# Opening a streaming encoder step by quarters of the features, with the core's branch behind it

## The chip, the cores and the metric

The kernel runs on the 8 cores of one Trainium2 chip. The time is the device time of the slowest core, in microseconds, from one launch; all cores start together and exchange nothing. Work is dealt by hand: each core owns 2 to 7 tiles of 128 tokens, and core 0 also has the sample group.

## The reference, cut to what matters

```python
mod = silu(c) @ w_ada + b_ada
shift, scale, gate = split(mod, 3)
h = rmsnorm(x, norm_g) * (1.0 + scale) + shift      # x: 4096 x 1024
rq, rk, rv, rg, aq, ak, av, ag = split(h @ w_in)     # one input projection
r_out = head_norm(retention(rope(rq), rope(rk), rv)) * silu(rg)
a_out = sliding_window_attention(aq, ak, av, sink) * silu(ag)
x = x + gate * (concat(r_out, a_out) @ w_out)
y = rmsnorm(x, final_g)
```

All is float32. `c` is one vector for the prompt and one for the sample group. No product with `w_in` can be right before `shift` and `scale` are known for the features that it sums over; both need all 1024 rows of their columns of `w_ada`, 8 MB in all.

## The kernel before, in words

A tile is 128 tokens. A dense product is one tile times one block of 512 columns of `w_in` or `w_out` (`rk`, `rv`, `kv` with 256, `aq`, `rq`, `rg`, `ag`, `o0`, `o1`); float32 accuracy comes from splitting both sides into a rounded high part (`hh`, `wh`) and a low part (`hl`, `wl`) and adding three passes (high by high, high by low, low by high), each of 8 matmuls over the features: 24 matmuls in one bank of PSUM. A step "D" is the first half of a product, "E" the second half and what empties it.

`Plan` deals the steps of every core into one list, `steps`; each engine walks the list and issues its share of each step, so the list is the order on every engine. Kinds that matter here: A (one 1 MB piece of `w_ada`: 128 of its rows, all 2048 columns of shift and scale, times `silu(c)`, L1171), M (copy the sum out of PSUM, L930, turn it by four transposes, L1161, add bias and gain, L936 and L939), S (load x by rows, sum of squares on ScalarE, L785, mean and power on GpSimd), V (spread 1/rms by a matmul, L1183, and scale the tile's x on VectorE, L924), P (scale and shift, round to `hh`), L (`hl`), W and Wl (round a quarter of a weight block to `wh`, L807, and subtract, L961, `wl`), U (state of the tiles ahead of the core's own). A tile ahead of the core's own (prefix tile) has only `rk` and `rv`.

SyncE issues all transfers in one queue, in order. Ahead of everything it issues the tables, x of tile 0 (by rows and by columns), the eight pieces of `w_ada`, `rk` in two halves, x of tile 1 and `rv` in two halves. Then each engine reads the core's number (`on_each_core`, L459) and finds its own leaf through three compares; the leaf of core 0 stands first and is reached without a jump, core 7's is reached by three jumps. The first instructions of every leaf are the same steps A, S, V, M, W, P.

Core 0 has no prefix and owns seven tiles and the sample group, in groups of up to three tiles; its first six products are `rk`, `rv` of tile 0, then of 1 and 2. Between products stand the retention steps: rotation of k (L910, L912, L916), transpose of k (kT, L1161), decayed v (VD, L1018), update of the state (upd, L1263 on TensorE and L1027 on VectorE). At the very end SyncE issues the two stores of the last tile, waits for all stores, and jumps from the leaf to the common end (L468).

## Time and profile before

| | us |
|---|---|
| median of 3 runs | 567.61 |
| lowest and highest | 566.18, 567.69 |
| the profiled execution | 566.17 |
| its span on core 0, the slowest | 564.4 |
| its span on core 7, core 5, core 3 | 557.9, 554.6, 541.7 |
| TensorE busy on core 0 | 513.3 (91%) |
| VectorE, ScalarE busy on core 0 | 337.2 (60%), 233.8 (41%) |

The span runs from the first to the last instruction of a core; 1.8 us of the profiled execution lie outside it. Busy shares are of the span. TensorE is idle for nearly all of the first 40 us.

### The profile page before, as it was taken

To read this page: it belongs to the slowest core of one execution; us is meant where nothing else is said; L and a number is where in the kernel's file an instruction comes from. 1 tells how busy PE (TensorE), PEld (TensorE's weight loads), DVE (VectorE), ACT (ScalarE), POOL (GpSimd) and SP (SyncE) were. 2 spreads that over 40 slices of the span, in tenths; PEclk is the share of its full clock that TensorE was granted. 3 is DMA by queue.
4 is the path that set the end of the run, shared out by engine and by line. 5 is a ranking of instruction groups with operands and counts; after the bars stand their busy time and mean duration, and the time that the engine had idled before them with its cause. 6 is when DMAs were issued, how large, how long until landed. Compare 5 with 4: busy or idle time off the path is not lost.

```text
span 564.4 us, 7642 instructions; the slowest of 8 cores (516.2 to 564.4 us)
## 1 busy us (share of the span) xinstructions
PE 513.3 (91%) x2820; PEld 419.2 (74%) x2820; DVE 337.2 (60%) x543; ACT 233.8 (41%) x465; POOL 32.1 (6%) x68
## 2 busy tenths in 40 slices
PE   1648988899999989999999999999999999799992
PEld 0015866777888868888897788887888887688882
DVE  0038455356686767766344677776666556777862
ACT  1036553427343459441153734345343253654411
POOL 1002100000000110010000000001001000000200
PEclk9968899799999999999999999999999999999998
DMA  7997379752422254453434122225344664324321
GB/s 214 343 341 257 109 257 296 258 226 80 161 75 77 74 172 170 154 199 111 150 144 155 56 93 77 94 73 159 119 141 151 194 228 161 132 93 150 111 113 25
DMA packets 21453, 87.39 MB, mean 155 GB/s; under 512 B 2296, under 2 KB 8448, under 8 KB 14240
## 3 DMA queue, kind: packets, MB, share of 16 engines
q1 hardware_dynamic: 21408, 86.82, 45.5%
q8 instruction: 25, 0.41, 0.3%
q14 instruction: 20, 0.16, 0.1%
HBM read 82.54 MB, written 4.33 MB: 154 GB/s over the span
## 4 chain that ended last, share of the span: by engine, by line
PE 75%; DMA 7%; ACT 6%; DVE 4%; issue 4%; POOL 2%; SPq 1%; DVEq 0%; ACTq 0%; POOLq 0%
PE bank L1227 29%; PE bank L1217 27%; DMA stage<-in_w_blocks 7%; PE bank L1161 5%; PE bank L1343 5%; PE bank L1326 3%; ACT x_t L795 2%; PE bank L1276 1%; PE bank L1287 1%; ACT p_sb L853 1%; PE bank L1288 1%; ACT wh L807 1%; PE bank L1263 1%; SPq L578 1%; PE bank L1236 1%
## 5 line engine op out<-in xcount | busy, mean ns | idle before, releaser
L961 DVE TENSOR_TENSOR wl<-stage,wh 128x1024 fp32r<-128x1024 f32 (+1 forms) x104 | 117.9, 1158 | 51.3 <-ACT wh L807 51.3
L807 ACT ACTIVATE wh<-stage 128x1024 fp32r<-128x1024 f32 (+1 forms) x104 | 100.2, 1003 | 68.3 <-DMA stage<-in_w_blocks 41.7
L1217 PE MATMUL bank<-wh,hh 128*128 128x512 f32 (+1 forms) x448 | 110.5, 389 | 5.3 <-ACT hh L801 3.6
L1227 PE MATMUL bank<-wh,hl 128*128 128x512 f32 (+1 forms) x448 | 106.3, 380 | 0.0
L1217 PEld LDWEIGHTS bank<-wh,hh 128*128 128x128 f32 x448 | 78.7, 191 | 23.7 <-issue 4.2
L1227 PEld LDWEIGHTS bank<-wh,hl 128*128 128x128 f32 x448 | 82.1, 193 | 16.3
L1227 PE MATMUL bank<-wl,hh 128*128 128x512 f32 (+1 forms) x224 | 61.5, 397 | 0.0
L1217 PE MATMUL bank<-wl,hh 128*128 128x512 f32 (+1 forms) x224 | 57.6, 379 | 0.0
L853 ACT ACTIVATE p_sb<-p_sb,small 128x256 f32<-128x256 f32 x64 | 31.6, 496 | 43.8 <-DVE small L1099 43.8
L1217 PEld LDWEIGHTS bank<-wl,hh 128*128 128x128 f32 x224 | 41.0, 191 | 8.1
L1227 PEld LDWEIGHTS bank<-wl,hh 128*128 128x128 f32 x224 | 38.5, 192 | 6.1 <-issue 0.7
L1217 PE MATMUL bank<-wh,y_t 128*128 128x512 f32 x128 | 32.2, 394 | 0.0
L1227 PE MATMUL bank<-wh,y_t 128*128 128x512 f32 x128 | 31.7, 390 | 0.0
L1087 DVE TENSOR_TENSOR p_sb<-bank,mask 128x512 f32<-128x512 f32 x32 | 19.9, 683 | 16.7 <-PE bank L1326 15.9
L1343 PEld LDWEIGHTS bank<-av_row,p_t 128*128 128x128 f32 x240 | 28.5, 192 | 0.5
L1343 PE MATMUL bank<-av_row,p_t 128*128 128x64 f32 x240 | 28.8, 273 | 0.0
L1227 PEld LDWEIGHTS bank<-wh,y_t 128*128 128x128 f32 x128 | 24.0, 188 | 5.2
L1217 PEld LDWEIGHTS bank<-wh,y_t 128*128 128x128 f32 x128 | 23.7, 188 | 4.8
L924 DVE TENSOR_TENSOR x_t<-x_t,bank 128x1024 f32<-128x1024 f32 x8 | 9.7, 1216 | 26.9 <-PE bank L1183 26.9
L832 ACT ACTIVATE gates<-bank 128x512 f32<-128x512 f32 x16 | 9.5, 595 | 38.3 <-PE bank L1227 34.7
L878 ACT ACTIVATE q_row<-rx 128x512 f32<-128x512 f32 x16 | 10.1, 631 | 34.5 <-DVE rx L1008 30.7
L795 ACT ACTIVATE x_t<-x_t,small 128x128 f32<-128x128 f32 x56 | 22.4, 484 | 4.1 <-DVE x_t L924 4.1
(125 smaller groups left out, 602.5 us busy)
## 6 DMA issues: line engine op xcount, KB each, us to landing
stage<-in_w_blocks SPq DMA_DIRECT2D x46, 1024.0 KB, 5.1
x_t<-in_x_cols SPq DMA_DIRECT2D x8, 512.0 KB, 4.2
late_rows<-in_w_ada SPq DMA_DIRECT2D x4, 1024.0 KB, 8.2
rx<-in_x_rows SPq DMA_DIRECT2D x8, 512.0 KB, 5.2
x_row<-in_x_rows SPq DMA_DIRECT2D x7, 512.0 KB, 4.9
out_y_own<-rx SPq DMA_DIRECT2D x7, 512.0 KB, 4.4
ret<-in_w_ada SPq DMA_DIRECT2D x3, 1024.0 KB, 12.6
stage<-in_w_kv SPq DMA_DIRECT2D x6, 512.0 KB, 4.5
```

Of the source, the lines that this page charges most:

```text
L795: last = A(x_t[:, m % 2, k], x_t[:, m % 2, k], ACT.Identity, bias=h_shift[:, k, c:c + 1], scale=h_scale[:, k, c:c + 1])
L807: A(weight_quarter(wh, q), raw_quarter(q), ACT.Copy).then_inc(w_hi, 1)
L853: last = A(p_sb[:, h], p_sb[:, h], ACT.Exp, bias=s_bias[:, h:h + 1], scale=SCORE_SCALE, accum_out=p_sum[:, h:h + 1])
L878: A(q_row[:, :], rx[:, slot, half], ACT.Square, scale=D ** -0.5, accum_out=f_ssq[:, slot, half:half + 1]).then_inc(f_sq, 1)
L924: V.tensor_tensor(x_t[:, m % 2], x_t[:, m % 2], tr_of(plan, kind, key)[:, 0:P].unsqueeze(1).to_broadcast([P, KC, P]), ALU.mult).then_inc(t ...
L961: V.tensor_tensor(weight_quarter(wl, key), raw_quarter(key), weight_quarter(wh, key).bitcast(F32), ALU.subtract).then_inc(w_lo, 1)
L1087: last = V.tensor_tensor(p_sb[:, 2 * b:2 * b + 2], s_banks[b][:, :].rearrange("p (h k) -> p h k", h=2), mask[:, :].unsqueeze(1).to_broadca ...
L1161: last = nc.tensor.transpose(out[:, c * P:(c + 1) * P], rows[:, c * P:(c + 1) * P], ident[:, :])
L1217: mm(z_bank[d % 2][:, 0:n], a, b, start=i == 0, stop=False)
L1227: last = mm(z_bank[d % 2][:, 0:n], a, b, start=False, stop=i == half - 1)
L1326: last = mm(s_banks[2 * g + j // 2][:, c:c + n_cols], aq_t[rows, key % 2, j, :], keys[rows, :], start=True, stop=True, tile_position=(g * ...
L1343: last = mm(out[:, c:c + HD], p_t[:, h, part, :], values[:, g * HD:(g + 1) * HD], start=part == 0, stop=part == 1)
```

## The change: what it does

The opening is cut into four quarters of the features (256 each). `w_ada` is laid out so that two pieces of 1 MB hold all that one quarter's shift and scale need. When they are in, a step MR copies the sum out and MS turns it by four small products with `fold` and adds bias and gain for that quarter only; H scales and rounds that quarter of tiles 0, 1 and 2 (tile 0 on VectorE, 1 and 2 on ScalarE), HL subtracts. A step D0 (s, m) runs the twelve matmuls of quarter s for tile m and both weight blocks, adding into four banks: `rk` and `rv` of tile 0 and of tile 1. After the fourth quarter the first four products are complete. The sum of squares of tiles 0 to 2 comes from ScalarE's squares of x by columns and a product with ones (Q), so x by rows isn't loaded for them.

These steps are the same for all cores and stand ahead of the branch (`self.shared`); the core's leaf has the rest. The leaves stand in the order of `LEAVES`: core 0 first (no jump), cores 7, 5 one jump, 2 two, 3 one, 6 and 1 two, 4 three. Tile 3's x gets a place of its own in `aq_t`, tile 2's in `late_rows`, so more of x can be on the way. `background` prepares less after some of the first products, and the first uses of U come later. The final wait for the last two stores stands behind the jump out of the leaf.

```diff
+LEAVES = [0, 7, 5, 2, 3, 6, 1, 4]
...
+    def _open(self):
...
+        put(("Q", 0), ("Q", 1), ("V", 0), ("V", 1))
+        put(("A", 0), ("A", 1), ("MR", 0), ("MS", 0))
+        put(("W", 0), ("W", 4), ("H", 0, 0), ("Wl", 0), ("Wl", 4), ("H", 1, 0), ("HL", 1, 0), ("D0", 0, 0), ("Q", 2))
+        put(("A", 2), ("A", 3), ("MR", 1), ("D0", 0, 1), ("V", 2), ("MS", 1))
+        put(("W", 1), ("W", 5), ("H", 0, 1), ("Wl", 1), ("Wl", 5), ("H", 1, 1), ("HL", 1, 1), ("H", 2, 0), ("HL", 2, 0), ("D0", 1, 0))
+        put(("A", 4), ("A", 5), ("MR", 2), ("D0", 1, 1), ("MS", 2), ("H", 0, 2), ("H", 1, 2), ("H", 2, 1), ("H", 2, 2))
+        put(("A", 6), ("A", 7), ("MR", 3), ("HL", 1, 2), ("W", 2), ("W", 6), ("Wl", 2), ("Wl", 6), ("HL", 2, 1), ("HL", 2, 2))
+        put(("D0", 2, 0), ("W", 3), ("W", 7), ("Wl", 3), ("MS", 3), ("D0", 2, 1))
+        put(("H", 0, 3), ("H", 1, 3), ("Wl", 7), ("HL", 1, 3), ("D0", 3, 0), ("D0", 3, 1), ("S", 3), ("H", 2, 3), ("HL", 2, 3))
+        self.shared = len(self.steps)
...
+            for s in range(STAGES):
+                load_ada_piece(2 * s)
+                load_ada_piece(2 * s + 1)
...
+                if s < 2:
+                    load_first_weights(s)
+                if s == 0:
+                    load_x_cols(any_plan, 2)
+            for s in range(2, STAGES):
+                load_first_weights(s)
...
-                sp.wait_ge(y_stored, 16 * (plan.n + 1))
+                sp.wait_ge(y_stored, 16 * (plan.n - 1))
...
+            on_each_core(sp, role_of(sp), program)
+            sp.wait_ge(last_stored, 2 * 16)
...
+                    elif kind == "D0":
+                        s, m = key
+                        pe.wait_ge(first_hi[m], s + 1)
+                        for some in ("hi hi", "lo hi", "hi lo"):
+                            if some == "lo hi":
+                                pe.wait_ge(first_lo[m], s + 1)
+                            a, b = (hl if some == "lo hi" else hh), (wl if some == "hi lo" else wh)
+                            for w in range(2):
+                                pe.wait_ge(w_lo if some == "hi lo" else w_hi, weights_through(STAGES * w + s))
+                                for k in range(2 * s, 2 * s + 2):
+                                    last = mm(first_banks[2 * m + w][:, :], a[:, m, k], b[:, w, k], start=k == 0 and some == "hi hi",
+                                              stop=k == KC - 1 and some == "hi lo")
```

SyncE's queue near its head, before, from the rows of x on (L578 are the pieces of `w_ada`, L593 the weight halves):

```order
L708 DMA x_row<-in_x_rows 128x1024
L599 DMA x_t<-in_x_cols 128x1024
L578 DMA ret<-in_w_ada 128x2048 x3
L578 DMA h_place<-in_w_ada 128x2048 x2
L578 DMA rx<-in_w_ada 128x2048
L578 DMA p_sb<-in_w_ada 128x2048
L578 DMA p_t<-in_w_ada 128x2048
L593 DMA stage<-in_w_blocks 128x2048 x2
L714 DMA late_rows<-in_x_rows 128x1024
```

And now (L625 the pieces, L644 the weight quarters, first `rk` then `rv`, L652 x by columns):

```order
L652 DMA x_t<-in_x_cols 128x1024 x2
L625 DMA h_place<-in_w_mod 128x2048 x2
L766 DMA ident<-in_ident_tab 128x128
L644 DMA stage<-in_w_blocks 128x1024
L644 DMA w_raw<-in_w_blocks 128x1024
L652 DMA late_rows<-in_x_cols 128x1024
L625 DMA p_sb<-in_w_mod 128x2048
L625 DMA p_t<-in_w_mod 128x2048
L644 DMA stage<-in_w_blocks 128x1024
L644 DMA w_raw<-in_w_blocks 128x1024
L625 DMA rx<-in_w_mod 128x2048
L625 DMA ret<-in_w_mod 128x2048 x3
```

The weights of quarter 0 stand behind two pieces instead of eight. Those of quarters 2 and 3 stand behind all eight.

TensorE in the opening, before (bank2 takes the modulation, bank0 the first product):

```order
L1171 MATMUL bank2<-ret,gates 32x512 x12
L1171 MATMUL bank2<-h_place,gates 32x512 x8
L1183 MATMUL bank6<-ident,small 128x128
L1171 MATMUL bank2<-rx,gates 32x512 x4
L1171 MATMUL bank2<-p_sb,gates 32x512 x4
L1171 MATMUL bank2<-p_t,gates 32x512 x4
L1161 MATMUL bank4<-ident,q_row 128x128 x4
L1217 MATMUL bank0<-wh,hh 128x512 x8
```

And now, the first quarter of tile 0 and the start of tile 1's (bank0 and bank1 are `rk`, `rv` of tile 0, bank3 and bank4 those of tile 1):

```order
L1290 MATMUL bank2<-h_place,gates 32x512 x8
L1300 MATMUL bank5<-small,q_row 128x2 x4
L1312 MATMUL bank0<-wh,hh 128x512 x2
L1312 MATMUL bank1<-wh,hh 128x512 x2
L1312 MATMUL bank0<-wh,hl 128x512 x2
L1312 MATMUL bank1<-wh,hl 128x512 x2
L1312 MATMUL bank0<-wl,hh 128x512 x2
L1312 MATMUL bank1<-wl,hh 128x512 x2
L1280 MATMUL bank6<-small,late_rows 128x1 x8
L1290 MATMUL bank2<-p_sb,gates 32x512 x4
L1290 MATMUL bank2<-p_t,gates 32x512 x4
L1312 MATMUL bank3<-wh,hh 128x512 x2
```

Twelve matmuls of a product pair stand between the pieces of the first and of the second quarter; the transposes of the modulation became four products of two columns.

TensorE on core 0 around the fifth product, `rk` of tile 2, before (L1183 spreads 1/rms, L1161 is the transpose of k, L1263 the update of the state):

```order
L1183 MATMUL bank6<-ident,small 128x128
L1217 MATMUL bank1<-wh,hh 128x512 x8
L1217 MATMUL bank1<-wl,hh 128x512 x4
L1227 MATMUL bank1<-wl,hh 128x512 x4
L1227 MATMUL bank1<-wh,hl 128x512 x8
L1161 MATMUL bank7<-ident,ret 128x128 x4
L1183 MATMUL bank6<-ident,small 128x128
L1217 MATMUL bank0<-wh,hh 128x512 x8
L1217 MATMUL bank0<-wl,hh 128x512 x4
L1263 MATMUL bank4<-ret 128x128 x4
L1227 MATMUL bank0<-wl,hh 128x512 x4
```

And now, from the branch on (L491 compares; L1270 transpose, L1322 spreading, L1401 update, L1354 and L1364 the two halves of a product):

```order
L491 COMPARE_AND_BRANCH x3
L1270 MATMUL bank6<-ident,ret 128x128 x4
L1322 MATMUL bank7<-ident,small 128x128
L1401 MATMUL bank4<-ret 128x128 x4
L1270 MATMUL bank6<-ident,ret 128x128 x4
L1354 MATMUL bank0<-wh,hh 128x512 x8
L1354 MATMUL bank0<-wl,hh 128x512 x4
L1401 MATMUL bank4<-ret 128x128 x4
L1364 MATMUL bank0<-wl,hh 128x512 x4
L1364 MATMUL bank0<-wh,hl 128x512 x8
L1354 MATMUL bank1<-wh,hh 128x512 x8
```

Both transposes, the spreading and one update, which stood between products, now follow one another ahead of the fifth product. What VectorE has there on core 0 (L1001 to L1007 are a rotation, L1123 decayed v, L1023 scales tile 3, L1132 updates the state):

```order
L1001 TENSOR_TENSOR swap<-bank0,rope 128x512
L1003 TENSOR_TENSOR ret<-bank0,rope 128x512
L1007 TENSOR_TENSOR ret<-ret,swap 128x512
L1123 TENSOR_TENSOR ret<-ret,vdec 128x512
L1023 TENSOR_TENSOR aq_t<-aq_t,bank7 128x1024
L1132 SCALAR_TENSOR_TENSOR st<-st,bank4 128x128 x4
L1001 TENSOR_TENSOR swap<-bank3,rope 128x512
L1003 TENSOR_TENSOR ret<-bank3,rope 128x512
L1007 TENSOR_TENSOR ret<-ret,swap 128x512
L1123 TENSOR_TENSOR ret<-ret,vdec 128x512
```

The scaling of tile 3 and the state update stand between the rotations of k of tile 0 and tile 1.

## Rows read from the trace of the kernel before

**Rows 1.** The view of the cores: span and mean granted TensorE clock of each:

```profile
core 0: 564.4 us, clock 0.974
...
core 5: 554.6 us, clock 0.978
...
core 7: 557.9 us, clock 0.986
```

**Rows 2.** Stretches of 5 us, core 0: busy us of PE, PEld, DVE, ACT, POOL; clock, DMA:

```profile
25.00:30.00 5.00, 4.16 (x18) 0.90 (x18) 1.22 (x1) 0.00 (x0) 0.00 (x0) 1.00 0.98 346
60.00:65.00 5.00, 5.00 (x25) 4.09 (x24) 0.69 (x1) 3.23 (x8) 0.74 (x2) 0.90 0.04 8
```

**Rows 3.** Timeline of TensorE, core 0: start us, us, what, then idle before and releaser:

```profile
12.65 1.94 PE L1171 MATMUL bank<-ret,gates 128*32 128x512 f32 x8 [12.65 <-DMA ret<-in_w_ada]
...
31.48 1.06 PE L1171 MATMUL bank<-p_sb,gates 128*32 128x512 f32 x8 [1.04 <-DMA p_sb<-in_w_ada]
34.61 1.93 PE L1171 MATMUL bank<-p_t,gates 128*32 128x512 f32 x8 [2.07 <-DMA p_t<-in_w_ada]
...
42.05 3.78 PE L1217 MATMUL bank<-wh,hh 128*128 128x512 f32 x8 [3.58 <-ACT hh L801]
...
48.51 1.99 PE L1227 MATMUL bank<-wh,hl 128*128 128x512 f32 x8
```

**Rows 4.** Timeline of VectorE, core 0, from the last piece to the first product:

```profile
36.61 0.69 DVE L930 COPY q_row<-bank 128x512 f32<-128x512 f32 x1 [6.82 <-PE bank L1171]
...
39.14 1.11 DVE L948 TENSOR_SCALAR x_t<-x_t,small 128x128 f32<-128x128 f32 x4
```

**Rows 5.** Timelines of ScalarE and VectorE, core 0: weights rounded, and the rest subtracted:

```profile
47.17 2.01 ACT L807 ACTIVATE wh<-w_raw 128x1024 fp32r<-128x1024 f32 x2 [2.24 <-DMA w_raw<-in_w_blocks]
...
50.60 4.63 DVE L961 TENSOR_TENSOR wl<-w_raw,wh 128x1024 fp32r<-128x1024 f32 x4
```

**Rows 6.** Timeline of TensorE, core 0, from the second product to the kv block:

```profile
56.92 0.46 PE L1183 MATMUL bank<-ident,small 128*128 128x128 f32 x2 [1.90 <-POOL small L741]
...
58.57 3.16 PE L1227 MATMUL bank<-wh,hl 128*128 128x512 f32 x8
...
72.29 1.98 PE L1227 MATMUL bank<-wh,hl 128*128 128x512 f32 x8
74.11 0.60 PE L1161 MATMUL bank<-ident,ret 128*128 128x128 f32 x4
...
74.69 2.07 PE L1217 MATMUL bank<-wh,hh 128*128 128x512 f32 x8
...
79.84 1.16 PE L1263 MATMUL bank<-ret 128*128 128x128 f32 x8 [2.17 <-DVE ret L1018]
...
100.36 0.45 PE L1161 MATMUL bank<-ident,ak_row 128*128 128x128 f32 x1 [3.85 <-ACT av_row L821]
```

**Rows 7.** Timelines of ScalarE on core 0 and 7, and of TensorE on core 7:

```profile
9.08 1.06 ACT L785 ACTIVATE x_row<-x_row 128x1024 f32<-128x1024 f32 x1 [6.45 <-issue]
...
30.20 1.06 ACT L785 ACTIVATE x_row<-x_row 128x1024 f32<-128x1024 f32 x1 [27.43 <-issue]
...
76.49 2.09 PE L1217 MATMUL bank<-wh,hh 128*128 128x512 f32 x8
```

**Rows 8.** Timeline of VectorE, core 0: state update, rotation, scaling of a tile:

```profile
69.23 0.88 DVE L1027 SCALAR_TENSOR_TENSOR st<-st,bank 128x128 f32<-128x128 f32 x4
70.02 0.68 DVE L910 TENSOR_TENSOR swap<-bank,rope 128x512 f32<-128x512 f32 x1
...
72.01 1.22 DVE L924 TENSOR_TENSOR x_t<-x_t,bank 128x1024 f32<-128x1024 f32 x1
```

**Rows 9.** Core 0's end: timeline of SyncE, its waits, and its transfers (us to landing):

```profile
558.95 0.60 SPq L694 DMA_DIRECT2D out_y_sample<-rx  x1
...
SPq L468 <- DMA out_y_sample<-rx: 1.7, 1, 1.7
...
out_y_sample<-rx SPq DMA_DIRECT2D x2, 128.0 KB, 2.3
```

More of the change, by code:

```diff
@@ L223, in dense @@
             else:
-                while ("L", self.h_of(key)) not in self.nth:
+                while self.h_of(key) >= FIRST and ("L", self.h_of(key)) not in self.nth:
                     go_on_preparing()
@@ L229, in dense @@
             put("D", (block, key))
-            for step in between.get(nth_dense, ()):
-                put(*step)
             short_steps()
@@ L295, in _deal, with put @@
         assert not prepare
+    def _open(self):
+        def put(*steps):
+            for kind, *key in steps:
+                self._put(kind, key[0] if len(key) == 1 else tuple(key))
+        put(("Q", 0), ("Q", 1), ("V", 0), ("V", 1))
[8 more added lines that the diff above has]
+        self.shared = len(self.steps)
     def _number(self):
@@ L765, in _ @@
             g.memset(norm_eps, NORM_EPS)
+            g.memset(ones, 1.0).then_inc(ones_set, 1)
             g.memset(gn_eps, GN_EPS)
-            on_each_core(pool, program)
+            place = role_of(pool)
+            steps_of(plans[0], plans[0].steps[:plans[0].shared])
+            on_each_core(pool, place, program)
         @block.scalar
@@ L887, in _ @@
             A(c_th, c_in, ACT.Tanh, scale=0.5).then_inc(c_tanh, 1)
-            on_each_core(act, program)
+            place = role_of(act)
+            steps_of(plans[0], plans[0].steps[:plans[0].shared])
+            on_each_core(act, place, program)
         @block.vector
@@ L1162, in turn_rows @@
                     return last
-                for kind, key in plan.steps:
-                    if kind == "A":
-                        r = key
-                        if r == 0:
+                for kind, key in steps:
+                    if kind == "Q":
+                        out = tr_bank_free(kind, key)
+                        if key == 0:
+                            pe.wait_ge(ones_set, 1)
+                        pe.wait_ge(ssq_done, key + 1)
+                        for k in range(KC):
+                            last = mm(out[:, 0:1], squares[:, k], ones[:, 0:1], start=k == 0, stop=k == KC - 1)
+                        last.then_inc(ssq_summed, 1)
+                    elif kind == "A":
+                        s, part = divmod(key, 2)
+                        if key == 0:
@@ L1346, in program @@
                     seen[kind] += 1
-            on_each_core(pe, program)
+            place = role_of(pe)
+            steps_of(plans[0], plans[0].steps[:plans[0].shared])
+            on_each_core(pe, place, program)
 def tables():
@@ L1428 @@
     shared = {"in_" + n: v for n, v in laid.items()}
-    maps = [dict(shared, in_role=np.array([[core]], np.int32)) for core in range(CORES)]
+    maps = [dict(shared, in_role=np.array([[LEAVES.index(core)]], np.int32)) for core in range(CORES)]
     got = run_bass_kernel_spmd(nc, maps, core_ids=list(range(CORES))).results
```

364 lines of the change are left out of this document (220 added, 144 removed).

## The prediction

> **What bounds the kernel now.** I read first the view of the cores: the time is that of core 0 (564.4 us), with core 7 6.5 us and core 5 9.8 us below [rows 1]. The profiled execution took 566.2 us, so 1.8 us lie outside the span; the median of the runs is 567.6 us, 1.4 us above it. From tile work on, the chain that ended last is nearly all TensorE, so what can be won early on core 0 comes off the end, as long as another core does not become the slowest.
>
> Next the stretches of 5 us: in the opening the core draws 346 GB/s, and hardly anything (8 GB/s) once the second weight block is in [rows 2]. So the opening is a wait for transfers. The timeline of TensorE shows what for: the eight 1 MB pieces of the modulation arrive one by one, the first at 12.65, the eighth at 34.61 us, which is (34.61 - 12.65) / 7 = 3.14 us for 1 MB; the first dense product starts at 42.05 us [rows 3]. The 7.4 us from the last piece to it go through a copy (VectorE, 36.61), turning and bias, scaling (39.14) and rounding [rows 4]. ScalarE gets the third half of the weights at 47.17 us [rows 5]. The fourth product, v of tile 1, has its last eight matmuls from 72.29 to 74.11 us, and the fifth, k of tile 2, begins at 74.69 us [rows 6]. I compare there, since both kernels have the same four products behind them.
>
> **The change part by part, on core 0.**
>
> Transfers. Ahead of the last weight quarter stand now 1.0 MB of x (tiles 0 and 1), 8 of modulation, 0.1 of tables, 0.5 of x (tile 2) and 4 of weights: 13.6 MB. Before, 13.1 MB had to be in for the third weight half, and it came at 47.17 us [rows 5]; 0.5 MB at 3.14 us per MB [rows 3] put the last quarter at 48.7 us. By the same pace, counted from 12.65 us with 2.1 MB in, modulation quarters 0 to 3 (3.1, 6.6, 9.6, 11.6 MB) are complete at 15.8, 26.8, 36.2 and 42.5 us, and the weights of quarter 2 (12.6 MB) at 45.6 us. Little is saved in bytes (two x_row loads went, x of tile 2 came); what changes is that TensorE need not wait for all of them.
>
> Chain of a quarter. From the second piece of a quarter to its first product the chain is the same with less in it (two scalings instead of four, a quarter instead of half a tile to round, products of two columns in place of the turning) [rows 4]: 7.4 us less some 2, an estimate. The first matmul comes at about 21 us instead of 42.05.
>
> TensorE. At full clock eight matmuls take 1.82 us by their starts (72.29 to 74.11) [rows 6], thus 2.7 us for the twelve of one tile and quarter; at the half clock of 42.05 us eight take 3.78 us [rows 3], so 5.7 us. Eight such steps are 22 or 45 us. Quarters 0 and 1 (four steps, 11 us at full clock) fit between 21 and 42 us even with their waits. The end is set by data: weights of quarter 2 at 45.6, rounded and subtracted (1.0 and 1.2 us a quarter) [rows 5] by 48, and TensorE then has tile 0 and 1 of quarter 2 and of quarter 3 to do, 4 x 2.7 = 11 us, with the fourth modulation turn between: 58.5 us if at 2.4 GHz. Some of it won't be: today a wait of 1.90 us for GpSimd at 56.92 is followed by eight matmuls in 3.16 us instead of 2.0 [rows 6]. I add 2 us (two thirds of one step at half clock, 1.2 GHz): the fourth product ends at **60.5 us**; both ends for the range are 57.5 and 66.
>
> Behind it. The shared part now ends with the four products, and rotations, transposes and the state update of tiles 0 and 1, which today lie between products, come after. In a row stand: transpose of k0 0.6, spreading for tile 3 0.4 [rows 6], VectorE's scaling of tile 3 1.2, its state update 0.9 and rotation of k1 3 x 0.68 = 2.0 [rows 8], transpose of k1 0.6; TensorE's own update lies under the scaling. That is 5.7 us, and k of tile 2 starts at 66.2 us. **Against 74.69 this is 8.5 us.** VectorE is what is late here: it does the scaling of tile 3, which nobody needs for long, ahead of the rotation of k1.
>
> Two waits of today that go. The update of tile 1 holds TensorE 2.17 us at 79.84 for VectorE's decayed values, themselves late by ScalarE's copy [rows 6]; now that update stands behind twelve matmuls with the copy done before: 2.2 us. At 100.36 TensorE waits 3.85 us for ScalarE's copy of the values, which stands behind weights that landed late [rows 6]: gate and table loads (some 2 MB) stand just ahead of them in the queue and now run earlier, while TensorE is in the stretch that draws 8 GB/s today [rows 2]. I count 1.5 us of it (bounds 0 and 3.8).
>
> The branch. Each engine picks its core's leaf by compares; formerly before anything, now behind the opening. ScalarE starts its first leaf work at 9.08 us on core 0, where no jump is taken, and at 30.20 on core 7 with three: 7.0 us for a jump under full transfers [rows 7]. The wait for the modulation hides it today all but some 1.8 us (k of tile 2 at 76.49 on core 7, 74.69 on core 0). Now the jump is taken with TensorE's work in front of it. Core 0 is still first and falls through: 0. Core 7 and 5 take one jump, up to 7 us. Core 7: no update chain there (k of tile 2 needs only one rotation), so that starts at 60.5 + 7 = 67.5 against 76.5; 9 us off, and 1.5 at the end, below: 557.9 - 10.5 = 547.4 us of span. Core 5 is lower still. Core 0 stays the slowest.
>
> The Trainium skill, "Runtime: NRT & Kernel Launch", section "Instruction fetch mechanics", says that fetch runs ahead in sequence only and that a jump out of the window has to fetch its page by a transfer. The trace agrees in kind: the delay grows with the jumps, 9.08 to 30.20 us. By it the cost of the new place of the branch falls on seven cores and not on the one that sets the time, so the sum stays as it is.
>
> The end. The wait for the last two stores now comes after the jump out of the leaf. Its wait shows 1.7 us at the branch line, the last store is issued at 558.95 us and lands after 2.3 [rows 9], and the span ends at 564.4, so some 2.5 us of the end are the jump and what follows. I count 1.5 us (0 to 2.5).
>
> Costs I set at nothing: ones, squares and sums of the square by TensorE (16 + 8 matmuls of one column) and the extra copies per quarter, hidden before 42 us where all engines wait for transfers; if the cover is gone (quarter 1), up to 2 us, inside my bounds. Tile four's place in aq_t delays nobody on core 0.
>
> **Sum:** 8.5 + 2.2 + 1.5 + 1.5 = 13.7 us. 566.2 - 13.7 = 552.5 for a profiled execution; with the 1.4 us between it and the median, **554 us** (span of core 0: 550.7).
>
> **The rivals.**
> (a) The full-clock case: no half-clock step and the data path exact, fourth product at 57.5, all of the 3.85 us and 2.5 us at the end: 3 + 2.3 + 1 more, 547.6 us. For it: transfers are steady [rows 2]. Against: waits stay between the steps. Chance 0.12 for 545 to 548.
> (b) The branch decides: core 0's engines too stand 7 us at it (554 + 7 = 561), or core 7's jump takes 17 us or more (its span then 557.4 or more, the time 560.6): 560.5 to 565 us. For it: engines fetch at once, and core 7 starts 21 us after core 0 [rows 7]. Against: one jump, not three, and none on core 0. Chance 0.14.
> (c) It does not do what it says: the time gained in the opening is given back, because the weights of the next blocks come no earlier and TensorE waits for them; within 0.3%. Against: the queue is idle at 60 to 65 us [rows 2]. Chance 0.03.
> (d) Slower: TensorE never leaves 1.2 GHz in the opening, because each burst is parted from the next by a wait for transfers. Today the pieces' first matmuls take 1.94 us at 12.65 and 1.06 only at 31.48, after a dense stretch, then 1.93 again at 34.61 [rows 3]. All eight steps at 5.7 us plus pieces at 1.9 us are 45.6 + 15.5 = 61 us from 15.6 us on: fourth product at 76.5, 16 us after the 60.5 above: 554 + 16 = 570 us. It decides once that end lies beyond 60.5 + 13.7 = 74.2 us, so with nearly all steps at half clock. Against: such slowness fills the waits, and today the clock came back within 6.5 us of work (3.78 us for eight at 42.05, 1.99 at 48.51) [rows 3]. Chance 0.05.
> The page "TensorE: Matmul & The Clock Gate", section "HAM oscillation — how this bites in real kernels", of the Trainium skill tells of just this: bursts shorter than the transfer waits between them, each one begun at half clock. By it the time is that of (d); the trace agrees for the pieces at 12.65 and 34.61 us (1.94 and 1.93 us), not for the one at 31.48 (1.06 us).
> The forecast itself, 548 to 560.5 us, has 0.66.
>
> **The numbers.** Likeliest 554 us. Range 546.5 to 562: it leaves out a little of (a), more than half of (b), and (c) and (d), 0.18 in all. A change under 0.3% (1.7 us) can't be told from none: faster 0.92, same 0.03, slower 0.05.
>
> **What would show it.** First dense matmul at about 21 us; last of the fourth product at 57.5 to 66 us, with the last weight quarter taken by ScalarE at 48.7 us; k of tile 2 near 66 us on core 0; on core 7 a gap with no releaser at the branch of up to 7 us; no 2 us wait ahead of the update of tile 1; the same order and durations from the fourth block on. The forecast is wrong if transfers by 4 KB rows are slower than 3.14 us per MB, if the clock stays at 1.2 GHz, or if core 0 waits after the branch for something not in this list.

## The result: slower by 3.8%

The changed kernel took 588.95 us (median of 4 runs, 587.08 to 591.45), the kernel before 567.65 us beside it; the ratio is 1.0384, 95% interval 1.0342 to 1.0426. The forecast was 554 us and faster. In some executions the cores of one die run at a lower clock and longer; ratios and intervals here leave these out, and e13 and e14 have no ratio because on their chip every run of the kernel before was of that kind. Core 0 is still the slowest, as forecast, and every core is longer than before [rows 1], core 0 by 22.7 us:

```profile
core 0: 587.1 us, clock 0.956
...
core 5: 556.1 us, clock 0.987
...
core 7: 563.4 us, clock 0.975
```

**The opening.** TensorE's timeline on core 0, in the changed kernel (start, us, line, operands, count, idle time ahead and what ended it). L1280 sums squares, L1290 are the modulation pieces, L1312 the dense products by quarters:

```profile
15.86 3.57 PE L1280 MATMUL bank<-small,late_rows 128*128 128x1 f32 x16 [1.21 <-ACT late_rows L857]
...
21.10 3.07 PE L1290 MATMUL bank<-h_place,gates 128*32 128x512 f32 x16
...
27.53 2.07 PE L1312 MATMUL bank<-wh,hh 128*128 128x512 f32 x4 [1.48 <-DVE hh L1052]
...
42.82 1.19 PE L1312 MATMUL bank<-wh,hh 128*128 128x512 f32 x4 [1.93 <-DVE hh L1052]
...
58.31 2.08 PE L1312 MATMUL bank<-wh,hh 128*128 128x512 f32 x4 [3.50 <-ACT wh L892]
```

The first dense matmul starts at 27.53 us, not at 21, since the first two pieces stand behind two sums of squares of 3.5 us each. Behind its waits TensorE ran slower: four matmuls took 2.08 us at 58.31, with a granted clock of 0.56 from 60 to 65 us, and 1.07 us in the stretch behind, at 1.00. The 3.50 us wait at 58.31 is for rounded weights, but not for their transfer. ScalarE's timeline there:

```profile
53.46 0.88 ACT L864 ACTIVATE x_t<-x_t,small 128x128 f32<-128x128 f32 x2 [9.08 <-DVE small L1040]
...
56.80 0.42 ACT L867 ACTIVATE hh<-late_rows 128x256 fp32r<-128x256 f32 x1
57.12 1.04 ACT L892 ACTIVATE wh<-stage 128x1024 fp32r<-128x1024 f32 x1
```

The row at 57.12 has no wait: its weights lay there (e4, below, takes them at 44.51 us). ScalarE was idle for 9.08 us at the tile's quarter 2, which waits for the turned modulation, which waits for TensorE. The DMA engines moved 7 GB/s between 55 and 60 us and nothing between 60 and 65. The fourth product ends at 73.09 us (before, 74.11 [rows 6]).

**Behind the fourth product**, TensorE on core 0 (L1270 transpose of k, L1401 update of the state, L1354 the fifth product), and what it waits for on ScalarE:

```profile
73.09 0.60 PE L1270 MATMUL bank<-ident,ret 128*128 128x128 f32 x4
73.53 0.39 PE L1322 MATMUL bank<-ident,small 128*128 128x128 f32 x2
80.18 2.04 PE L1401 MATMUL bank<-ret 128*128 128x128 f32 x8 [6.26 <-ACT ret L899]
85.28 1.09 PE L1270 MATMUL bank<-ident,ret 128*128 128x128 f32 x4 [3.06 <-DVE ret L1007]
86.02 3.15 PE L1354 MATMUL bank<-wh,hh 128*128 128x512 f32 x8
```

```profile
75.28 3.18 ACT L880 ACTIVATE aq_t<-aq_t,small 128x128 f32<-128x128 f32 x8 [0.95 <-DVE aq_t L1023]
78.49 1.06 ACT L886 ACTIVATE hh<-aq_t 128x1024 fp32r<-128x1024 f32 x1
79.45 0.58 ACT L899 ACTIVATE ret<-bank 128x512 f32<-128x512 f32 x1
```

The first update writes the bank that holds v of tile 1. ScalarE's copy out of it (79.45) stands behind the scaling and rounding of tile 3. That is 12.9 us where the prediction has 5.7, so k of tile 2 starts at 86.02 us (before, 74.69 [rows 6]): **core 0 is now 11.3 us late.** The 2.17 us wait of [rows 6] is gone and the 3.85 us one became 1.53.

**The gate's rows**, TensorE on core 0 (L1373, the gate's modulation):

```profile
120.35 1.93 PE L1373 MATMUL bank<-late_rows,gates 128*32 128x256 f32 x16 [7.33 <-DMA late_rows<-in_w_gate]
122.21 3.78 PE L1354 MATMUL bank<-wh,hh 128*128 128x512 f32 x8
```

The rows of the second gate product go into the buffer that the first releases. The first runs at 104.07 us and the wait begins at 113.0, 9 us later; before, the two stood 13.7 us apart (89.56 and 103.30). The buffer was free at 105.1 us, but SyncE issued the load 5.6 us later:

```profile
110.76 0.44 SPq L628 DMA_DIRECT2D late_rows<-in_w_gate  x1
```

Ahead of it in SyncE's queue stood weight loads that waited for VectorE to release their buffers (20.9 us in four waits from 95 to 123 us), and from 106 to 110 us the DMA engines moved next to nothing. From its issue the load took 9.5 us. The wait of 7.33 us and half clock behind it make the lag 13.9 us at the first `aq` product (122.21 against 108.34).

**Two sums of squares in a row** (L873 on ScalarE), and TensorE at 231 us:

```profile
223.62 1.04 ACT L873 ACTIVATE x_row<-x_row 128x1024 f32<-128x1024 f32 x1
224.56 0.19 ACT L873 ACTIVATION_READ_ACCUMULATOR x_row<-x_row 128x1 f32 x1
228.04 1.06 ACT L873 ACTIVATE x_row<-x_row 128x1024 f32<-128x1024 f32 x1 [3.29 <-DMA x_row<-in_x_rows]
```

```profile
231.05 6.54 PE L1484 MATMUL bank<-av_row,p_t 128*128 128x64 f32 x32 [1.89 <-DVE y_t L1178]
```

Stretches of core 0 (busy time of the engines, then granted clock, DMA share, GB/s):

```profile
220.00:230.00 10.00, 8.54 (x42) 6.54 (x40) 3.34 (x7) 6.68 (x14) 1.41 (x4) 1.00 0.53 181
230.00:240.00 10.00, 8.95 (x38) 8.43 (x39) 5.48 (x7) 7.54 (x15) 0.84 (x3) 0.58 0.19 62
```

One buffer takes the rows of x; the second sum waits 3.29 us for them and holds up the attention's copies, TensorE waits, and its clock is 0.58 (before, 1.00 from 230 to 240 us). By the third product with `w_out` (251.15 against 227.06 before) the lag is 24.1 us. The end gives 1.4 back: the last store is issued 4.0 us ahead of the end of the span (583.08 of 587.1), before 5.45.

**The branch** on other cores (cores 7 and 4, one and three jumps), TensorE's wait there:

```profile
77.64 0.77 PE L1322 MATMUL bank<-ident,small 128*128 128x128 f32 x2 [4.82 <-issue]
```

```profile
84.10 0.77 PE L1322 MATMUL bank<-ident,small 128*128 128x128 f32 x2 [12.63 <-issue]
```

### The profile page after: what moved, and what is told of

Same layout as the page of the kernel before. It is cut to its first block, busy times and chain, and to the rows that moved or that the text cites. A ratio compares the mean times of both kernels' runs of the same rounds, so it can differ in the third digit from the quotient of the medians.

```text
span 587.1 us, 7859 instructions; the slowest of 8 cores (527.4 to 587.1 us)
## 1 busy us (share of the span) xinstructions
PE 530.3 (90%) x2896; PEld 440.3 (75%) x2896; DVE 342.3 (58%) x567; ACT 235.6 (40%) x467; POOL 29.2 (5%) x66
## 4 chain that ended last, share of the span: by engine, by line
PE 80%; DVE 6%; ACT 5%; DMA 3%; issue 3%; ACTq 1%; POOL 1%; DVEq 0%; SPq 0%; POOLq 0%
PE bank L1364 27%; PE bank L1354 26%; PE bank L1484 5%; PE bank L1312 5%; PE bank L1270 5%; PE bank L1467 3%; DMA late_rows<-in_w_gate 2%; PE bank L1280 2%; PE bank L1414 1%; ACTq L482 1%; PE bank L1401 1%; PE bank L1290 1%; PE bank L1426 1%; ACT p_sb L939 1%; PE bank L1427 1%
## 5 line engine op out<-in xcount | busy, mean ns | idle before, releaser
L1354 PE MATMUL bank<-wh,hh 128*128 128x512 f32 (+1 forms) x416 | 102.7, 390 | 0.3 <-ACT wh L892 0.3
L1364 PE MATMUL bank<-wh,hl 128*128 128x512 f32 (+1 forms) x416 | 96.4, 374 | 0.0
L1354 PEld LDWEIGHTS bank<-wh,hh 128*128 128x128 f32 x416 | 74.0, 193 | 16.8 <-issue 3.4
L1364 PEld LDWEIGHTS bank<-wh,hl 128*128 128x128 f32 x416 | 74.3, 188 | 14.5
L1364 PE MATMUL bank<-wl,hh 128*128 128x512 f32 (+1 forms) x208 | 56.0, 391 | 0.0
L1354 PE MATMUL bank<-wl,hh 128*128 128x512 f32 (+1 forms) x208 | 52.5, 374 | 0.0
L1354 PEld LDWEIGHTS bank<-wl,hh 128*128 128x128 f32 x208 | 37.6, 189 | 7.3
L1364 PEld LDWEIGHTS bank<-wl,hh 128*128 128x128 f32 x208 | 35.2, 189 | 5.7 <-issue 0.7
L1354 PE MATMUL bank<-wh,y_t 128*128 128x512 f32 x128 | 32.4, 395 | 1.4 <-issue 1.4
L1484 PE MATMUL bank<-av_row,p_t 128*128 128x64 f32 x240 | 31.7, 290 | 1.9 <-DVE y_t L1178 1.9
L1484 PEld LDWEIGHTS bank<-av_row,p_t 128*128 128x128 f32 x240 | 31.1, 207 | 2.8 <-DVE y_t L1178 2.3
L1364 PE MATMUL bank<-wh,y_t 128*128 128x512 f32 x128 | 33.0, 402 | 0.0
L1364 PEld LDWEIGHTS bank<-wh,y_t 128*128 128x128 f32 x128 | 25.1, 196 | 5.6
L1354 PEld LDWEIGHTS bank<-wh,y_t 128*128 128x128 f32 x128 | 23.6, 188 | 6.6 <-issue 1.8
L948 ACT ACTIVATE p_t<-bank 128x512 f32<-128x512 f32 x16 | 9.6, 598 | 31.4 <-PE bank L1270 31.4
L1280 PE MATMUL bank<-small,late_rows 128*128 128x1 f32 x48 | 9.4, 325 | 12.3 <-ACT late_rows L857 12.3
```

The costliest lines, as they stand in the source:

```text
L1280: last = mm(out[:, 0:1], squares[:, k], ones[:, 0:1], start=k == 0, stop=k == KC - 1)
L1354: mm(z_bank[d % 2][:, 0:n], a, b, start=i == 0, stop=False)
L1364: last = mm(z_bank[d % 2][:, 0:n], a, b, start=False, stop=i == half - 1)
L1484: last = mm(out[:, c:c + HD], p_t[:, h, part, :], values[:, g * HD:(g + 1) * HD], start=part == 0, stop=part == 1)
```

## The experiments

What core 0 of each profile shows, and the time as a ratio to the kernel before on the same chip. "fourth" is the end of the fourth product, "o" the start of the third product with `w_out`; a blank was not read out.

| kernel | first dense | fourth | k of tile 2 | first aq | o | ratio, 95% |
|---|---|---|---|---|---|---|
| before | 42.05 | 74.11 | 74.69 | 108.34 | 227.06 | 1 |
| changed | 27.53 | 73.09 | 86.02 | 122.21 | 251.15 | 1.0384 (1.0342 to 1.0426) |
| e1 tile 3 later | | 74.09 | 81.31 | 118.99 | 248.26 | 1.0329 (1.0266 to 1.0391) |
| e2 sums one ahead | | | 85.18 | 120.55 | 257.84 | 1.0695 (1.0636 to 1.0754) |
| e3 gate earlier | | | 85.58 | 113.72 | 243.53 | 1.0350 (1.0313 to 1.0387) |
| e4 weights ahead | | 66.98 | 79.91 | 115.68 | 244.50 | 1.0299 (1.0270 to 1.0329) |
| e6 sum of tile 5 back | 29.38 | 73.04 | 85.98 | 123.82 | 243.28 | 1.0306 (1.0272 to 1.0339) |
| e7 four repairs | 28.26 | 65.94 | 72.76 | 105.58 | 224.31 | 1.0005 (0.9980 to 1.0030) |
| e8 and later due | 29.36 | 67.62 | 70.60 | 103.74 | 222.47 | 0.9914 (0.9887 to 0.9941) |
| e9 opening order | 26.70 | 66.44 | 69.42 | 102.08 | 220.82 | 0.9895 (0.9865 to 0.9926) |
| e12 e8, three jumps | 28.09 | 67.4 | 88.45 | 121.32 | 240.00 | 1.0200 (1.0150 to 1.0250) |
| e13 scaling behind | 27.36 | 63.55 | 66.52 | 100.28 | 218.96 | none |
| e14 gate gap | 28.33 | | | 97.87 | 218.69 | none |

The theory: the change lost its time to the order of steps on engines that work in order (banks, buffers and copies that wait behind other work), and to the clock behind each such wait. Rivals: transfers bind the opening; the branch holds the engines; or it is one loss that moves on when a repair takes it away.

### e1: prepare tile 3 behind the copy

```diff
-            for _ in range({1: 2, 2: 0, 3: 2, 4: 0, 6: 0}.get(nth_dense, 4)):
+            for _ in range({1: 0, 2: 0, 3: 4, 4: 0, 6: 0}.get(nth_dense, 4)):
```

> The changed kernel, but the spread, the scaling, the sum of squares and the loads of tile 3 are placed after the copy of the second value product instead of ahead of it. The first state update shares a PSUM bank with that product and waited 6.26 us (at 80.18 us) for ScalarE's copy, which stood behind the scaling of tile 3. Theory (the chain behind the fourth product is a chain of handshakes through ScalarE): the copy comes some 6 us earlier, k of tile 2 starts on core 0 at about 80 us instead of 86.02, and the median falls by 5 to 7 us from 588.95, to about 583. Rival (the rotation of k1 on VectorE is what is late, the bank wait is cover for it): k of tile 2 stays at 84 us or later and the time falls by less than 2 us. Second rival: tile 3 is now late for its first product, so the gain is given back later: k of tile 2 at 80 us and the time within 2 us of 588.95.

Measured: 586.20 us, ratio 1.0329, some 3 us less than the changed kernel, with intervals that overlap. TensorE on core 0:

```profile
74.09 0.60 PE L1270 MATMUL bank<-ident,ret 128*128 128x128 f32 x4
75.96 1.13 PE L1401 MATMUL bank<-ret 128*128 128x128 f32 x8 [1.27 <-ACT ret L899]
80.15 1.09 PE L1270 MATMUL bank<-ident,ret 128*128 128x128 f32 x4 [3.06 <-DVE ret L1007]
81.03 0.63 PE L1322 MATMUL bank<-ident,small 128*128 128x128 f32 x2
81.31 3.76 PE L1354 MATMUL bank<-wh,hh 128*128 128x512 f32 x8
```

The wait for the bank fell from 6.26 to 1.27 us and the chain from 12.9 to 7.2 (74.09 to 81.31), as the theory has it. By the first `aq` product only 3.2 of it is left: the gate's rows take the rest (a wait of 7.76 us there).

### e2: sums of squares one tile ahead

```diff
-        prepare = [..., ("S", 4), ("L", 3), ("V", 4), ("P", 4), ("S", 5), ("L", 4), ("S", 6)]
-        prepare += [... for m in range(5, M) for x in (("V", m), ("P", m), ("L", m), ("S", m + 2)) ...]
+        prepare = [..., ("S", 4), ("L", 3), ("V", 4), ("P", 4), ("S", 5), ("L", 4)]
+        prepare += [... for m in range(5, M) for x in (("V", m), ("P", m), ("S", m + 1), ("L", m)) ...]
```

> The changed kernel, but in the steps that prepare tiles 4 to 6 the sum of squares runs one tile ahead, not two at once, so no two of them stand back to back on ScalarE with their single buffer of x rows. Theory (the second step of the loss, +8 us between first aq and the products at 230 to 251 us, comes from ScalarE waiting 3.29 us for x rows of tile 6 and the half clock that follows TensorE's wait): this step goes and the median falls by 6 to 10 us, to 579 to 583; the granted clock of core 0 in 230 to 240 us is above 0.9 instead of 0.58. Rival (the clock falls there because of the load on the die and not because of the wait): the clock stays near 0.6 there, and the time falls by less than 3 us.

Measured: 604.64 us, ratio 1.0695: 16 to 18 us slower than the changed kernel (by the medians and by the ratios), far off both. The edit makes a loss of its own, TensorE waiting twice for the power of the sum that was only just taken:

```profile
224.38 0.77 PE L1322 MATMUL bank<-ident,small 128*128 128x128 f32 x2 [6.92 <-POOL small L811]
...
240.45 0.77 PE L1322 MATMUL bank<-ident,small 128*128 128x128 f32 x2 [7.87 <-POOL small L811]
```

So it decides nothing on the two sums; it shows that a lead of one tile is too short here. e6 puts the question better.

### e3: gate products one place earlier

```diff
-        gate[0:0] = [None, None]
+        gate[0:0] = [None]
```

> The changed kernel, but each product of the gate's modulation stands one product earlier, as it did in the kernel before, so that the row buffer is free for the next load one product sooner. Theory: the wait of 7.33 us for gate piece 1 at 120.35 us on core 0 goes nearly whole (under 1.5 us left), and so does the half clock behind it; the median falls by 5 to 9 us, to 580 to 584. Rival (the load is late because SyncE issues it late, its queue being held in the opening): the wait for the gate piece is of the same length, only one product earlier, and the time falls by less than 2 us.

Measured: 585.96 us, ratio 1.0350. The second gate product (109.66 us) has no wait, where it had 7.33 us; 1.27 us are left at the third, at full clock:

```profile
120.79 1.07 PE L1373 MATMUL bank<-late_rows,gates 128*32 128x256 f32 x16 [1.27 <-DMA late_rows<-in_w_gate]
```

On core 0 this is 8.5 us at the first `aq` and 7.6 at the third `o`. The four runs range from 581.94 (the profiled one) to 587.17, so the median gives only a part, 2 to 3 us. The edit moves the load forward in SyncE's queue too, ahead of two weight loads: it is issued at 101.76 us, right behind the first gate product (100.17 us, 1.26 us long). So theory and rival are each half right, the load's own time and its late issue both made the wait. What it is worth in the median I can't tell apart from the spread.

### e4: weights ahead of the tiles' quarter 2

```diff
-        put(("A", 4), ("A", 5), ("MR", 2), ("D0", 1, 1), ("MS", 2), ("H", 0, 2), ("H", 1, 2), ("H", 2, 1), ("H", 2, 2))
-        put(("A", 6), ("A", 7), ("MR", 3), ("HL", 1, 2), ("W", 2), ("W", 6), ("Wl", 2), ("Wl", 6), ("HL", 2, 1), ("HL", 2, 2))
-        put(("D0", 2, 0), ("W", 3), ("W", 7), ("Wl", 3), ("MS", 3), ("D0", 2, 1))
+        put(("A", 4), ("A", 5), ("MR", 2), ("W", 2), ("W", 6), ("D0", 1, 1), ("Wl", 2), ("Wl", 6), ("W", 3), ("W", 7))
+        put(("MS", 2), ("H", 0, 2), ("H", 1, 2), ("H", 2, 1), ("H", 2, 2), ("A", 6), ("A", 7), ("MR", 3), ("HL", 1, 2), ("HL", 2, 1), ("HL", 2, 2))
+        put(("D0", 2, 0), ("Wl", 3), ("MS", 3), ("D0", 2, 1))
```

> The changed kernel, but the rounding of weight quarters 2 and 3 (and the low part of 2) stands ahead of the rounding of the tiles' quarter 2 on ScalarE and VectorE. Theory (the opening is bound by the order of work on ScalarE and VectorE, not by transfers): the fourth product ends on core 0 near 67 to 69 us instead of 73.09, and the median falls by 4 to 6 us, to 583 to 585. Rival (transfers bound): ScalarE would wait for the weights as long as it now waits for the tiles, the fourth product ends at 73 us or later and the time is within 2 us of 588.95 or slower.

Measured: 583.62 us, ratio 1.0299, 4.8 us less than the changed kernel; the fourth product ends at 66.98 us. No step from 49 us on waits, and all run at full clock. Transfers did not bind this part.

### e5: the end alone, on the kernel before

```diff
-                sp.wait_ge(y_stored, 16 * (plan.n + 1))
+                sp.wait_ge(y_stored, 16 * (plan.n - 1))
...
+            sp.wait_ge(last_stored, 2 * 16)
```

> The kernel before, with one part of the change alone: the wait for the last two stores stands behind the jump out of the leaf. Theory (the end is a store's landing plus a jump, and the two now overlap): 1.2 to 1.6 us faster, ratio about 0.9975. Rival (the jump is hidden anyway or the landing only moves the wait): within 0.3 us of the kernel before.

Measured: 565.27 us, ratio 0.9987 (0.9958 to 1.0016). The runs can't tell 1.4 us from nothing. The profile can: from the last store's issue to the end of the span it is 4.0 us (560.09 to 564.1), and 5.45 before.

### e6: the sum of tile 5 ahead of the scaling of tile 4

```diff
-("V", 4), ("P", 4), ("S", 5), ("L", 4), ("S", 6)
+("V", 4), ("S", 5), ("P", 4), ("L", 4), ("S", 6)
```

> The changed kernel, but the sum of squares of tile 5 stands ahead of the scaling of tile 4 again, as in the kernel before, and no longer directly ahead of that of tile 6; all sums stay two tiles ahead, so GpSimd's power function is not the last to come (which held TensorE 6.92 and 7.87 us where the sums ran one tile ahead). Theory (ScalarE's 3.29 us wait for the x row of tile 6 and what follows it cost 8 to 10 us between 220 and 251 us): ScalarE does not wait there, the granted clock stays 1.0 in 220 to 240 us, and the time falls by 6 to 10 us, to 579 to 583. Rival (the loss there has another source, such as the issue wait of 1.43 us and the clock of the die): under 3 us.

Measured: 582.49 us, ratio 1.0306, 4.4 us less. The stretch on core 0:

```profile
230.00:240.00 10.00, 10.00 (x62) 8.84 (x62) 7.00 (x9) 9.97 (x20) 0.75 (x2) 1.00 0.26 78
```

TensorE is busy throughout at clock 1.00, where the changed kernel has 0.58. From first `aq` to third `o` it takes 119.5 us as against 128.9, the 9.5 us lie in the theory's 6 to 10, so here the clock came back with the wait gone. In the time half of that shows: this profile had come to `aq` 1.6 us later, and 3.1 us more went behind the third `o`, where I have no one wait for it.

### e7: four repairs together; e8: and the updates due later

e7 has the edits of e1, e3, e4 and e6. e8 adds:

```diff
-                after(2, "upd", own)
+                after(2 + 2 * (nth_dense < FIRST_PRODUCTS), "upd", own)
...
-                after(2, "kT", own)
+                after(2 + 2 * (nth_dense < FIRST_PRODUCTS), "kT", own)
```

> The changed kernel with four repairs together: tile 3 prepared behind the copy of the second value product, weight quarters 2 and 3 rounded ahead of the tiles' quarter 2, gate products one place earlier, the sum of squares of tile 5 ahead of the scaling of tile 4. Theory (four separate handshake losses that add up: 6 + 6 + 5 + 8 us less what overlaps): k of tile 2 starts at 74 to 75 us on core 0, the time falls by 18 to 24 us, to 565 to 571, about that of the kernel before. Rival (they are one loss that moves: what one repair gives the next wait takes): 575 us or more.

> As the run with four repairs, and the transpose of k and the state update of tiles 0 and 1 fall due two places later, so that k of tile 2 stands directly behind the fourth product on TensorE. Theory (the chain behind the fourth product, 12.9 us in the changed kernel, is only handshakes with VectorE and ScalarE that can lie under the next product): k of tile 2 starts on core 0 within 1 us of the end of the fourth product, at about 68 us, and the time is 4 to 7 us below that of the four repairs, 559 to 566 us, faster than the kernel before. Rival (the weights of the next block, or the copies now behind, come too late and take it back): within 2 us of the four repairs, with a new wait of TensorE at 85 to 110 us.

Measured, e7: 565.23 us, ratio 1.0005. The four repairs are worth 21.5 us together (1.0384 less 1.0005, of 567.65), all of the loss. Taken by themselves they gave 3.1 + 1.9 + 4.8 + 4.4 = 14.2 us, each known to some 3 us only. So for the most part they are losses of their own, and the rival of one loss that moves falls; the other 7 us are more than the sum of the parts, as when one repair alone leaves its gain to the next wait (seen in e1).

e8: 560.59 us, ratio 0.9914: 5 us less than e7 and faster than before. TensorE on core 0:

```profile
67.62 0.60 PE L1270 MATMUL bank<-ident,ret 128*128 128x128 f32 x4
69.49 1.13 PE L1401 MATMUL bank<-ret 128*128 128x128 f32 x8 [1.27 <-DVE ret L1007]
70.45 0.39 PE L1322 MATMUL bank<-ident,small 128*128 128x128 f32 x2
70.60 2.09 PE L1354 MATMUL bank<-wh,hh 128*128 128x512 f32 x8
```

Three us between the fourth and fifth product, not the one expected, since one update still stands there; k of tile 1 is turned later, under a product. The fifth product runs at full clock (2.09 us for eight, 3.51 in e7). When the weights are free to be rounded, ScalarE shows when they land:

```profile
48.60 1.06 ACT L892 ACTIVATE wh<-stage 128x1024 fp32r<-128x1024 f32 x1 [1.10 <-DMA stage<-in_w_blocks]
49.91 1.06 ACT L892 ACTIVATE wh<-w_raw 128x1024 fp32r<-128x1024 f32 x1 [0.25 <-DMA w_raw<-in_w_blocks]
```

### e9 and e13: the opening in another order

e9 is e8 with this edit; e13 is e9 with `V` of tile 2 behind the work on quarter 1 of tiles 0 and 1.

```diff
-        put(("Q", 0), ("Q", 1), ("V", 0), ("V", 1))
-        put(("A", 0), ("A", 1), ("MR", 0), ("MS", 0))
+        put(("Q", 0), ("A", 0), ("Q", 1), ("V", 0), ("A", 1), ("MR", 0), ("V", 1), ("MS", 0))
...
-... ("D0", 0, 0), ("Q", 2))
-        put(("A", 2), ("A", 3), ("MR", 1), ("D0", 0, 1), ("V", 2), ("MS", 1))
+... ("D0", 0, 0))
+        put(("A", 2), ("A", 3), ("MR", 1), ("Q", 2), ("MS", 1), ("D0", 0, 1), ("V", 2))
```

In e13 the last step of that line stands ahead of `("H", 2, 0)` in the next line instead.

> As the run with repairs and later due places, and the opening's steps in another order: the pieces of the first modulation quarter and its scaling stand between the sums of squares instead of behind both, the sum for tile 2 fills the wait for the second quarter's copy, and the second turn of the modulation stands ahead of the dense products of tile 1. Theory (the opening is still held by the order of steps, not by transfers: the last weight quarter was rounded at about 51 us there and the fourth product ended at 67.62): first dense matmul at 26 to 27 us instead of 29.36, the fourth product ends at 62 to 64 us, and the time falls by 3 to 5 us, to 555.5 to 557.5. Rival (transfers and the half clock fill what is gained): fourth product at 66 us or later and the time within 1.5 us of 560.59.

> As the run with the opening's steps in another order, and VectorE's scaling of tile 2 stands behind its work on quarter 1 of tiles 0 and 1, where it had stood ahead of it and waited 2.75 us for TensorE. Theory (the 3 us won at the first dense matmul were lost again there: TensorE waited 2.25 us at 42.45 us and ran at half clock behind it): TensorE has no wait above 0.5 us between 37 and 46 us, the fourth product ends at 62.5 to 64.5 us, and the time falls by 2 to 4 us, to 557 to 559. Rival (from there on transfers bind; the last weight quarter was rounded at 50.16 to 51.2 us): the fourth product stays at 65.5 us or later, the time within 1.5 us of 560.8.

Measured, e9: 560.80 us, ratio 0.9895, not to be told from e8 (expected, 555.5 to 557.5). The first dense matmul came at 26.70, but the fourth product ended at 66.44 and not by 64; the gain went here:

```profile
42.45 1.59 PE L1311 MATMUL bank<-wh,hh 128*128 128x512 f32 x4 [2.25 <-DVE hh L1051]
```

e13 took that wait away (no wait of TensorE above 0.5 us between 37 and 46 us) and the fourth product ended at 63.55, as expected. The time stayed, 560.95 us, where 557 to 559 were expected. Part is a wait for transfers behind the opening. ScalarE on core 0 in e13, where the weights that stand ahead of the copy of the values land as late as in e9 (there at 86.73):

```profile
86.07 1.06 ACT L891 ACTIVATE wh<-stage 128x1024 fp32r<-128x1024 f32 x1 [5.37 <-DMA stage<-in_w_blocks]
```

TensorE then waits 3.83 us for the copy behind it (1.57 in e9). Still e13 is 1.9 us ahead of e9 at the third `o`. Behind it e13 loses 2.8 us to e9. Some 2 of them, an estimate from the clock alone, lie from 350 to 400 us, at 0.96 with nothing changed there (1.00 in e9):

```profile
350.00:400.00 50.00, 49.52 (x288) 42.79 (x288) 34.52 (x66) 22.12 (x46) 3.64 (x4) 0.96 0.24 79
```

Whether e13 is faster than e9 stays open.

### e14: more room between the gate products

e13, and `gate[3:3] = [None]`.

> As the run beside it, and one more dense product between the first and the second product of the gate's modulation, whose rows come into one buffer. Theory (TensorE's wait of 3.56 us for these rows is the load's own time, counted from the release of the buffer; a place one product later covers it): no wait for the rows above 0.5 us on core 0 before 130 us and 2 to 3.5 us less time than the run beside it, 554 to 557. Rival (the load is held back in the queue by what stands ahead of it and only the place of the wait moves): a wait of 2 us or more for rows or for weights somewhere in 95 to 130 us, and less than 1 us won.

Measured: 561.22 us, not to be told from e13. The wait for the gate's rows is gone (1.70 us in e13) and the first `aq` starts 2.4 us earlier, but at the third `o` the two are 0.3 us apart. In between, TensorE of e14 has no wait, and yet its granted clock is 0.81 from 105 to 115 us and 0.94 to 125 (1.00 in e13). Why it fell there is open, so this run decides little on the gap.

### e12: core 0 with three jumps

```diff
-LEAVES = [0, 7, 5, 2, 3, 6, 1, 4]
+LEAVES = [4, 7, 5, 2, 3, 6, 1, 0]
```

on e8.

> As the run with repairs and later due places, but core 0 and core 4 change places in the list of leaves, so that core 0 (the slowest) takes three jumps behind the opening and core 4 none. Theory (a jump costs what the changed kernel's other cores show: 12.63 us of TensorE for three jumps on core 4, 8.5 to 10.7 for two): k of tile 2 starts on core 0 at 80 to 84 us instead of 70.60 and the time is 9 to 13 us longer, 570 to 574. Rival (the wait at the branch is a wait for slower engines that would be late anyway): less than 3 us longer.

Measured: 576.65 us, ratio 1.0200, 16 us more than e8. VectorE on core 0:

```profile
81.74 0.69 DVE L1001 TENSOR_TENSOR swap<-bank,rope 128x512 f32<-128x512 f32 x1 [17.89 <-issue]
```

The jumps do stop the engines, for longer than expected (17.9 us on VectorE, which waits 0.5 us at this place in e8; 17.9 us at k of tile 2). The rival that this wait covers others falls. The changed kernel spares core 0 this.

## Why the prediction was wrong, step by step

The span of core 0 was forecast at 550.7 us and came out at 587.1. Of these 36.4 us, 12.6 lie in the end of the fourth product, 7.2 in the chain behind it, 6.2 from there to the first `aq` and 10.2 from there to the third `o`.

**Transfers: nearly right.** The last weight quarter was forecast at 48.7 us; where ScalarE was free for it (e8), it took it at 49.91, 50.73 at the latest (e4).

**First matmul at 21 us: missed, 27.53.** The chain of a quarter was taken from [rows 4], with the sums of squares (2 x 3.5 us on TensorE) set at nothing as hidden by waits for transfers. But the sums stood ahead of the pieces: e9, with one sum ahead of each piece, runs the first at 14.60 us and the second at 20.61, neither with a wait, where 15.8 was forecast for both. The chain itself was nearly right: from the second piece to the first dense matmul e9 takes 6.1 us (20.61 to 26.70), forecast 5.4.

**"The end is set by data", fourth product at 60.5: failed, 73.09,** 7 us beyond the upper bound of 66. This is the first of the two steps that overturned the sum. I followed TensorE and the queue of transfers, but not the lists of ScalarE and VectorE between them. Steps of quarter 2 and 3 stood there behind steps that wait for TensorE's own last turn. By e4 that order costs 6.1 us, by e13 that of the rest of the opening 3.4 more (66.98 to 63.55; e7 and e8, with the opening of e4, read 65.94 and 67.62, so these figures hold to about 1 us). 3 us above 60.5 remain, and they are TensorE's own work: the sum starts quarter 2 at 48 us, but in e13, without a wait, the turn of quarter 2 and the sixteen matmuls of the last two pieces hold TensorE from 48.23 to 50.95. The sum has no term for them. The Trainium skill, "PSUM — Partial Sum Buffer", section "Engine vs sequencer instructions", says that the queues of ScalarE and VectorE are strictly first in, first out. The trace agrees: ScalarE idles 9.08 us with weights in reach.

**The chain of 5.7 us behind it: failed, 12.9.** The second such step. I wrote that "TensorE's own update lies under the scaling". It could not: the update's bank was that of v of tile 1 (bank4 in the order shown ahead of the prediction), and the copy out of it stood behind tile 3's scaling on ScalarE. e1 gives 5.0 of that wait back, e8 brings the whole to 3.0 us. "VectorE is what is late here" was half right: its rotation is the 3.06 us wait.

**Waits that go: one right, one right in part by luck.** The 2.17 us are gone. The 3.85 us became 1.53, a gain of 2.3 where I counted 1.5, but in a kernel in which TensorE came there 8 us later. In the kernels that come there earlier than the kernel before it takes from 1.5 to 3.8 us (1.51 in e7, 3.02 in e8, 1.57 in e9, 3.83 in e13). From k of tile 2 to the first `aq` e8 takes 33.1 us and the kernel before 33.7, so of the 3.7 us counted for the two waits 0.5 came; a wait of 2.04 us for the gate's rows is new there.

**Not in the sum at all:** the gate's rows, 7.33 us, and the two sums with one buffer, some 9.5 us with the clock behind them (e6). The change also has `gate[0:0] = [None, None]`, which puts the gate's products two places later in the list, and an order of `prepare` that puts the sum of tile 5 right ahead of that of tile 6. The prediction names neither and counts on "the same order and durations from the fourth block on". In both, a single buffer is filled again too late for its next use; e3 and e6 show them.

**The branch: right in place, one jump about in size.** Core 0 fell through. On core 7 k of tile 2 starts 6.7 us after the fourth product (I had up to 7), 4.8 of them a wait without a releaser, and three jumps cost core 0 18 us in e12. The price is not the same for each jump: VectorE stood 9.0 us for the one of core 7 and 16.7 for the three of core 4. The span of core 7 was forecast at 547.4 us and is 563.4, as the late fourth product hits it too; it stays below core 0. The Trainium skill, "Runtime: NRT & Kernel Launch", section "Instruction fetch mechanics", has a taken branch out of the window fetch its target before it goes on; e12 fits that, with 16 us in the time, though no row shown here is of the fetch itself.

**The end: right,** 1.4 us against 1.5.

**The rival on the slow side** had the time from a half clock in all eight steps. The clock did fall, in about three steps (granted 0.63 from 30 to 35 us, 0.76 from 45 to 50, 0.56 from 60 to 65), the last two behind waits of the order: from 37 us on e13 runs the same matmuls at full clock. The first step is as slow in e13 (2.07 us for four at 27.36). The sign was given by another mechanism.

With the order mended (e8), the kernel is 0.86% faster than before (0.6 to 1.1%), about 5 us and not the forecast 13.7: 4.1 us at k of tile 2 and 4.6 at the third `o`. Of what is missing, 4.4 us lie ahead of k of tile 2 (the fourth product at 67.6, not 60.5, less what the shorter chain gives back) and 3.2 between it and the first `aq`.

## What to carry to other kernels

When steps of several engines are dealt from one list, a change of place has to be read on every engine: for each moved step ask what stands ahead of it, which bank or buffer it needs, and who empties that, behind what. A saving in data counts only up to the first step that waits for another engine, and behind most such waits here the clock fell as well. A single buffer needs its release and next use apart by the length of its load and of what the queue holds ahead of it. And whatever else a change moves in the list belongs in the sum, however far from its main idea.
